# Weight rows placed in sixteen separate stretches of memory, one for each DMA engine

**Profiler page.** How to read it: one execution, slowest core, us unless ns; L and a number is a source line. 1 busy time by engine, 2 the same in 40 slices (tenths; PEclk the granted TensorE clock), 3 DMA queues, 4 the chain that set the end, 5 groups by cost and what they waited for, 6 DMA issues and landing times.

```text
span 1222.7 us, 15023 instructions; the slowest of 8 cores (1218.1 to 1222.7 us)
## 1 busy us (share of the span) xinstructions
PE 1047.6 (86%) x6586; PEld 425.1 (35%) x6586; DVE 478.7 (39%) x764; ACT 101.9 (8%) x237; POOL 37.5 (3%) x68
## 2 busy tenths in 40 slices
PE   0377799898989999999989899989998888678776
PEld 0354565747522233333333222222222223233222
DVE  5757654655521222345332100040479385502002
ACT  0000010000000101010111000020100101014001
POOL 0000000000000000000000100020101101000001
PEclk9998999898988788899999888878999999989998
DMA  9999999999999999999999999989999999999995
GB/s 295 334 347 338 342 343 339 345 343 347 343 345 343 344 340 343 337 345 342 344 334 345 343 343 346 341 278 325 346 344 344 347 346 334 345 344 346 346 345 189
DMA packets 30147, 410.46 MB, mean 336 GB/s; under 512 B 3354, under 2 KB 3866, under 8 KB 5122
## 3 DMA queue, kind: packets, MB, share of 16 engines
q1 hardware_dynamic: 30082, 409.50, 97.8%
HBM read 408.21 MB, written 1.28 MB: 335 GB/s over the span
## 4 chain that ended last, share of the span: by engine, by line
PE 48%; DMA 45%; DVE 5%; issue 1%; ACT 0%; POOL 0%; SPq 0%; DVEq 0%; POOLq 0%; ACTq 0%
DMA raw<-weights 45%; PE bank L441 34%; PE bank L538 4%; PE bank L535 3%; PE bank L494 2%; DVE uc L1057 1%; PE bank L459 1%; DVE products L1056 1%; PE bank L623 1%; DVE acc L876 1%; PE bank L565 1%; PE bank L507 1%; DVE acc_odd L876 1%; PE bank L587 0%; PE bank L575 0%
## 5 line engine op out<-in xcount | busy, mean ns | idle before, releaser
L441 PE MATMUL bank<-raw,h 128*32 128x512 f32 (+1 forms) x3840 | 475.7, 646 | 29.0 <-DMA raw<-weights 26.1
L441 PEld LDWEIGHTS bank<-raw,h 128*32 128x32 f32 (+1 forms) x3840 | 119.4, 115 | 324.7 <-issue 272.9
L876 DVE SCALAR_TENSOR_TENSOR acc<-raw,cond,acc 128x512 f32<-128x512 f32 x168 | 125.5, 747 | 174.9 <-DMA raw<-weights 174.9
L535 PE MATMUL bank<-h,raw 128*128 128x256 f32 x512 | 125.9, 407 | 30.0 <-DMA raw<-weights 30.0
L538 PE MATMUL bank<-raw,h 128*128 128x512 f32 x256 | 117.9, 614 | 15.4 <-DMA raw<-weights 15.4
L876 DVE SCALAR_TENSOR_TENSOR acc_odd<-raw,cond,acc_odd 128x512 f32<-128x512 f32 x168 | 125.2, 745 | 0.0
L535 PEld LDWEIGHTS bank<-h,raw 128*128 128x128 f32 x512 | 103.5, 205 | 52.0 <-DMA raw<-weights 36.7
L441 PE MATMUL bank<-raw,o 128*32 128x512 f32 (+1 forms) x768 | 101.9, 699 | 0.0
L1056 DVE TENSOR_TENSOR products<-u,cw 128x1612 f32<-128x1612 f32 x32 | 58.8, 1837 | 70.0 <-POOL u L1165 70.0
L494 PE MATMUL bank<-raw,uc 128*64 128x512 f32 x256 | 63.9, 642 | 21.8 <-DMA raw<-weights 21.8
L494 PE MATMUL bank<-raw,h 128*64 128x512 f32 x256 | 62.3, 628 | 21.3 <-DMA raw<-weights 21.3
(11 more groups left out here) (113 smaller groups left out, 413.0 us busy)
## 6 DMA issues: line engine op xcount, KB each, us to landing
raw<-weights SPq DMA_DIRECT2D x190, 2048.0 KB, 29.3
raw<-weights SPq DMA_DIRECT2D x3, 1024.0 KB, 10.9
cached<-cached SPq DMA_DIRECT2D x4, 640.0 KB, 24.1
x<-xT SPq DMA_DIRECT2D x2, 1024.0 KB, 30.0
raw<-weights SPq DMA_DIRECT2D x2, 512.0 KB, 30.6
cw<-conf_w SPq DMA_DIRECT2D x1, 496.0 KB, 30.6
new_k<-k_own SPq DMA_DIRECT2D x1, 416.0 KB, 31.4
new_v<-v_own SPq DMA_DIRECT2D x2, 208.0 KB
```

The lines of the kernel that those rows point to most:

```text
L441: mm = pe.matmul(bank[a][T32 * c:T32 * c + hi - lo, 0:CHUNK], tokens[:, lo:hi], w[:, c, :], start=k == 0, stop=k == last)
L535: mm = pe.matmul(out[:, b * TL:(b + 1) * TL], w[:, t, at:at + P], h[:, kk, :], start=kk == 0 and b == 0, stop=kk == KD - 1 and b == 1)
L876: dve.scalar_tensor_tensor(to[:], w[:, t, :], cond[:, kk:kk + 1], to[:], ALU.mult, ALU.add)\
```

**Old kernel.**

- median of 3 runs: 1226.98 us (1222.36 to 1227.06)
- profiled execution, its own time: 1224.51 us
- its span, slowest core: 1222.7 us (all cores 1218.1 to 1222.7)
- TensorE matmul busy: 1047.6 us, 86%
- TensorE weight load busy: 425.1 us, 35%
- VectorE busy: 478.7 us, 39%
- ScalarE, GpSimd busy: 101.9 us, 37.5 us
- DMA: 410.46 MB, mean 336 GB/s
- chain that ended last: PE 48%, DMA 45%, DVE 5%

**Reference program.**

```python
D_MODEL, SEQ, DEC_SEQ, DEPTH, E_MIX = 2048, 128, 256, 2, 4096
# every layer
m = silu(cond) @ w_ada + b_ada                 # w_ada (2, 2048, 6144)
shift, scale, gate = split(m, 3)
h = y * (1 + scale) + shift
# layer 0: attention heads and short convolution
q, k, v, ga, bg, cg, xin, gb = split(h @ w_in_even, 8)      # (2048, 16384)
o_a = attention(q, k, v) * silu(ga)   # neighbourhood + context keys, or context alone
o_b = silu(gb) * bg * dwconv(cg * xin, conv_short_w)
o = concat([o_a, o_b]) @ w_out_even                          # (4096, 2048)
# layer 1: Conformer convolution
a, b, g = split(h @ w_in_odd, 3)                             # (2048, 12288)
u = silu(layernorm(dwconv(a * sigmoid(b), conv_conf_w) + conv_conf_b))
o = (u * silu(g)) @ w_out_odd                                # (4096, 2048)
# every layer
y = layernorm(ALPHA * y + gate * o, ln_g, ln_b)
```

**Change tried.** The host lays out the same rows differently. Before, pair m is one block, with rows 0 to 127 behind one another. After, the array has 16 stretches of 27,758,080 bytes; stretch e holds, for all pairs in turn, rows 8e to 8e + 7 with the same pitch of 16,896 bytes, 25,952,256 bytes in all, and the rest is unused. The DMA takes the rows of a pair from all 16 stretches.

```diff
 PAIR = 2
 PITCH = PAIR * SLOT + P
+ENGINES = 16
+EACH = P // ENGINES
+STRETCH = 24 * 2 ** 18 + 2592256 // 4
 RAW = 6
...
                 whole = unit_landed[m % RAW]
+                rows = weights[:, EACH * PITCH * m:EACH * PITCH * (m + 1)].rearrange("e (i m) -> e i m", i=EACH)
                 if m == 0:
...
                 for lo, hi, done in pieces:
-                    sp.dma_start(raw[m % RAW][:, lo:hi], weights[m, :, lo:hi]).then_inc(done, 16)
+                    sp.dma_start(raw[m % RAW][:, lo:hi], rows[:, :, lo:hi]).then_inc(done, 16)
...
-    weights = np.zeros((N_PAIRS, P, PITCH), np.float32)
-
-    def of_unit(n):
-        return weights[n // PAIR, :, SLOT * (n % PAIR):SLOT * (n % PAIR + 1)]
+    weights = np.zeros((ENGINES, STRETCH), np.float32)
+    by_row = weights[:, 0:N_PAIRS * EACH * PITCH].reshape(ENGINES, N_PAIRS, EACH, PITCH)
+
+    def to_unit(n, rows):
+        by_row[:, n // PAIR, :, SLOT * (n % PAIR):SLOT * (n % PAIR + 1)] = rows.reshape(ENGINES, EACH, SLOT)
```

More of the change, by code:

```diff
@@ L1192 @@
     w_odd = a["w_in_odd"][0].reshape(KD, P, 3 * E_MIX)
-    weights = np.zeros((N_PAIRS, P, PITCH), np.float32)
-    def of_unit(n):
-        return weights[n // PAIR, :, SLOT * (n % PAIR):SLOT * (n % PAIR + 1)]
+    weights = np.zeros((ENGINES, STRETCH), np.float32)
+    by_row = weights[:, 0:N_PAIRS * EACH * PITCH].reshape(ENGINES, N_PAIRS, EACH, PITCH)
+    def to_unit(n, rows):
+        by_row[:, n // PAIR, :, SLOT * (n % PAIR):SLOT * (n % PAIR + 1)] = rows.reshape(ENGINES, EACH, SLOT)
     def put(n, rows_by_block):
         k, _, m = rows_by_block.shape
-        of_unit(n)[:] = rows_by_block.transpose(1, 0, 2).reshape(P, k * m)
+        to_unit(n, rows_by_block.transpose(1, 0, 2).reshape(P, k * m))
     for n, (kind, i, part) in enumerate(UNITS):
@@ L1210 @@
                 rows = w_even[part, :, sections[kind] * D:(sections[kind] + 1) * D]
-            of_unit(n)[:] = rows.reshape(P, -1, P)[:, wide_columns(kind, i), :].reshape(P, SLOT)
+            to_unit(n, rows.reshape(P, -1, P)[:, wide_columns(kind, i), :].reshape(P, SLOT))
             continue
```

**Effect.** The edit cost 46.3% of the run time.

The changed kernel takes 1791.8 us (median of 4 runs, 1779.99 to 1826.88) against 1224.88 us for the kernel before: ratio 1.463, 95% interval 1.459 to 1.467. It is 46% slower. Two of these four runs, both runs of the compact layout in eights and one of the two with halves further down were slow runs (the cores of one die over 1% longer than those of the other, at a lower clock, or the run over 1.5% above the fastest), which is a matter of a few per cent beside a loss of over 40%.

The account below looks back on a forecast made before the run. The stream of weights was taken as the bound: 409.5 MB at 344 GB/s are 1190 us, plus some 15 us for the last matmuls and 18 us for the start and the dip, all staying; forecast 1226 us, range 1208 to 1244.

Parts of the forecast that it names:

- theory P: Theory from the experiments, for the source in 16 groups of 8: what counts is which partitions an engine writes; no size.
- The step that failed first: Weight DMAs: the change moves no bytes, instruction or wait; only row places move, from 135,168 to 27,758,080 bytes apart.
- The step on the limit: Weight stream: the flat 344 GB/s, 762 ns a row, looks like a limit of the engines rather than collisions in memory.
- The strongest way to slower: Weight reads: places far apart, on cores that may share memory, cost 2% a row, 24 us, to 1250 us; slower 0.27.
- the other half of that sentence: Weight stream: no engine's slack covers it, so 190 pairs carry all of a row's added 15 ns, 24 us.

Follow-up runs that it names:

- the compact layout in eights: Changed kernel with each pair again one block, 512 bytes free behind every eight rows, source in 16 groups of 8: 1756.02 us against 1242.95 for the kernel before.
- the two with halves: Changed kernel with compact places and each pair in two DMAs of 64 partitions, each from 8 groups of 8 rows: 2113.85 us.

**Why the prediction was wrong.**

**What was predicted, and what came.** No change was forecast, 1226 us with a range of 1208 to 1244; the kernel took 1791.8 us against 1224.88 before, 1.463 times as long.

**Main cause.** The change also altered how the source of each weight DMA is described: 16 groups of 8 rows with two steps, instead of 128 rows with one. With the rows back in their compact block and only the grouping by eight kept, the kernel took 1756 us against 1243 for the kernel before, so the grouping alone makes some 513 of the 567 us; the rest lies between runs on different chips and isn't attributed. With the rows as far apart as in the change and a single step between all 128, it took 1251 us (before: 1243). With the compact block and groups of four instead of eight, also with two steps, it took 1246 us (before: 1244). So neither the distances nor a source of two steps costs anything of note, while 16 groups of eight cost some 500 us or more.

**Why groups of eight are slow.** A row then occupies its engine for 1135 to 1142 ns (median), where groups of four showed 642 and the kernel before 629, and the queue fills 98.7% of sixteen engines' span, so that none is free to make up for it. The traces don't record which engine writes which partition, so theory P was neither shown nor refuted. What they do show looks like engines that meet in twos and halve each other's rate, in these points: groups of four rows keep the rate of before (1246 against 1244 us); the slow rows gather below and around 1222 ns, two times the floor of 611; with eight engines and groups of four (32 partitions a DMA) 99% of the rows take 620 ns or less; and with eight engines and groups of eight, with the packet records strung into engines by their times, exactly two engines had a mean row of over 625 ns in 22 of 73 stretches of 100 us, and never just one. Two points don't fit: with eight engines and groups of eight, meeting all the time would have given some 3600 us, an estimate from the slow row's 1142 ns, and the kernel took 2114 us; and in the changed kernel the engines aren't slow in single pairs, but all sixteen alike, within 7% of one another in each of the 32 stretches that could be read so. So that engines are slow in twos is shown for eight engines; that they hold each other up is a reading; that the partitions they write decide it was the author's estimate, which nothing here shows; and why with sixteen engines all are slow nearly all the time, and with eight only now and then, stays open.

**The step that failed first.** The prediction said that the change moved no instruction and that only the places of the rows were new. It read the new access pattern as a matter of addresses. The pattern is part of the instruction: its issue grew from 328 to 537 ns (medians), and the same 409.5 MB, put at 1190 us of stream, took 1788 us at the mean rate of 229 GB/s. The rows do end in the same partitions, as the prediction said, but whether the same engine brings them was taken as unchanged. That each engine carries eight neighbouring rows, and so that the sixteen rows being read at once lay 135,168 bytes apart before, was the intention behind the change; nothing in the profile before had shown it, and the expectations that speak of the read or the rows of one engine assume it too.

**The step on the limit.** The prediction read the flat rate of 344 GB/s as a limit of the DMA engines, 762 ns a row. The mean is right (763 ns), the reading is wrong: 51% of the rows took under 640 ns, with a floor of 611, which for sixteen engines is 429 GB/s. Flat rate and full DMA share say that the engines always had a row in hand, not that they were the limit. What does hold the mean row at 763 ns and the stream at 344 GB/s was not shown: all eight cores streamed in every run, and no run varied that.

**The strongest way to slower.** The prediction named far places as the cost, 2% a row, 1250 us. The run with far places and one step took 1251 against 1243 us, one run each, so that mechanism, if it exists, is worth some 8 us, and nearly all of the 567 us came from another one. Whether two cores share memory no run shows. What held was the other half of that sentence: the stream has no slack, and whatever a row costs comes back in full. On the slowest core the span went from 1222.7 to 1794.5 us, a factor of 1.47, and its mean row from 763 to 1135 ns, a factor of 1.49.

**What to carry to other kernels.**

When a diff reshapes the source or the target of a DMA, treat it as a new instruction: 16 groups of eight rows in place of 32 groups of four made the kernel 1.4 times slower (1756 against 1246 us) with the same bytes, the same partitions and nearly the same addresses. To place rows in separate stretches, keep one step between all 128 rows (1251 us here); groups of four kept the time in a compact block (1246 us) and weren't run far apart. After any such edit look at the duration of the issue instruction, which tells that the form is new but not what it costs (535 ns with the harmless groups of four too), and at the distribution of row durations, not at the DMA share, which stood at 98 to 99% in the slow kernel as well. An equal-step pattern written in more dimensions can fall back to the plain form, so an experiment on the form needs a gap that keeps the two steps different: without it the kernel written in eights took 1244 us and the issue 327 ns, as before the change.

**What the runs showed of the hardware that was not expected.**

- Address spacing hardly mattered in this stream: groups of eight rows 135,168 bytes or 27.8 MB apart gave 1243 and 1251 us in the plain form; in the form of eights, four spacings from 2.6 to 29.5 MB gave 1792 to 1836 us, and 135,680 bytes gave 1756.
- Eight DMA engines at their floor move some 215 GB/s, on all eight cores at once: 1930 us for the whole kernel. Sixteen engines, with the source in groups of eight, moved 215 to 230 GB/s over most of the span, little more than eight undisturbed ones.
- DMAs whose source had 8 groups ran on half of the engines: the queue's share of sixteen engines' span was 50.0% and 50.5%. With 16 groups, 32 groups or 128 rows at one step it was 97.3 to 99.1%. Other counts weren't tried.
- The slow form has better stretches: in the changed kernel the rate of the slowest core rose to 289 GB/s in the middle of the span and fell back, and late in the run, when cores 3 and 5 had ended or nearly so, core 2 stayed at 227 GB/s while core 4 moved 297. What brings the engines into and out of this state wasn't tried.
